# Prompt attention: TensorE takes its steps in pairs instead of one by one

### What does this kernel compute?

```python
def fox_block(q, k, v, fq, fk, q_pos, k_pos):
    s = jnp.einsum('bqhd,bkhd->bhqk', q, k) * (HEAD_DIM ** -0.5)
    s = s + jnp.swapaxes(fq, 1, 2)[..., :, None] - jnp.swapaxes(fk, 1, 2)[..., None, :]
    mask = (k_pos[None, :] <= q_pos[:, None])[None, None]
    p = jax.nn.softmax(jnp.where(mask, s, -jnp.inf), axis=-1)
    return jnp.einsum('bhqk,bkhd->bqhd', p.astype(v.dtype), v)
```

### What does the change do?

The generator takes two steps at a time. In an even step it gives both transposes, then both scores with the exponentials that follow each, then the values of the first step; in an odd step only the values of the second step (and whatever else that step had) are left. The buffers, the leads (`LEAD` 23, `AHEAD` 3) and every instruction stay as they were.

```diff
@@ -996,13 +996,18 @@
     for s in range(PAIR):
         b, kt = TURNS_OF[s % SLOTS]
         blk = NB * (s // SLOTS) + b
-        if s + AHEAD - 1 < end:
-            yield "rest", s + AHEAD - 1, 0
-        if s + AHEAD < end:
-            yield "turn", s + AHEAD, 0
-        if s + LEAD < end:
-            yield "score", s + LEAD, 0
-        yield from exponentials(s + LEAD - 1, last)
+        if s % 2 == 0:
+            if s + AHEAD - 1 < end:
+                yield "rest", s + AHEAD - 1, 0
+            for n in (s + AHEAD, s + AHEAD + 1):
+                if n < end:
+                    yield "turn", n, 0
+            if s + AHEAD < end:
+                yield "rest", s + AHEAD, 0
+            for n in (s + LEAD, s + LEAD + 1):
+                if n < end:
+                    yield "score", n, 0
+                yield from exponentials(n - 1, last)
         yield "values", s, 0
```

### Where does the old version spend its time?

One profiled execution on the slowest core, in us unless ns is written; L12 is line 12 of the kernel. 1 busy time (PEld: TensorE's weight loads), 2 busy tenths in 40 slices (PEclk: granted clock), 3 DMA queues, 4 the chain that ended last, 5 costly groups with the idle time before them and its releaser, 6 DMA issues. The chain is left out here.

```text
span 3511.3 us, 61012 instructions
## 1 busy us (share of the span) xinstructions
PE 3187.4 (91%) x22604; PEld 2932.6 (84%) x22604; DVE 1989.2 (57%) x3345; ACT 1445.7 (41%) x2433; POOL 268.0 (8%) x273
## 2 busy tenths in 40 slices
PE   4999997589999999786895999999999999999997
PEld 2999997168877788554785999999999999999997
DVE  4656663568887789443563445454445445454443
ACT  2344442068877788333232323323232322323231
POOL 0000001011111111110000000020002000020001
PEclk7999998689999999898997999999999999999999
DMA  5566565844343431696777322252223322242221
GB/s 189 200 224 239 204 226 172 283 106 118 82 117 82 116 82 35 200 327 216 201 224 234 104 84 84 86 183 87 86 90 138 131 84 84 93 176 94 85 84 38
DMA packets 350295, 499.23 MB, mean 142 GB/s; under 512 B 24944, under 2 KB 282488, under 8 KB 343481
## 3 DMA queue, kind: packets, MB, share of 16 engines
q1 hardware_dynamic: 338253, 453.81, 41.3%
q0 software_dynamic: 11904, 43.79, 3.4%
HBM read 377.14 MB, written 107.95 MB: 138 GB/s over the span
## 5 line engine op out<-in xcount | busy, mean ns | idle before, releaser
L2272 PE MATMUL c_psu<-c_hT,c_up_hi 128*128 128x272 f32 x4096 | 682.7, 289 | 29.3 <-DVE c_up_lo L2194 19.8
L2272 PEld LDWEIGHTS c_psu<-c_hT,c_up_hi 128*128 128x128 f32 x4096 | 582.8, 189 | 30.5 <-DVE c_up_lo L2194 20.2
L2214 DVE TENSOR_TENSOR c_ffT<-c_ffT,c_psd 128x544 f32<-128x544 f32 x512 | 369.4, 721 | 398.3 <-PE c_psd L2289 392.0
L2154 ACT ACTIVATE c_relu<-c_psu 128x544 f32<-128x544 f32 x128 | 80.0, 625 | 997.3 <-PE c_psu L2272 997.3
L2289 PE MATMUL c_psd<-c_a_hi,c_dn_hi 128*128 128x272 f32 x2048 | 423.7, 288 | 3.6 <-DVE c_ffT L2214 3.6
L2272 PE MATMUL c_psu<-c_hT,c_up_lo 128*128 128x272 f32 x2048 | 425.6, 289 | 0.0
L2289 PE MATMUL c_psd<-c_a_hi,c_dn_lo 128*128 128x272 f32 x2048 | 423.9, 288 | 0.0
L2289 PE MATMUL c_psd<-c_a_lo,c_dn_hi 128*128 128x272 f32 x2048 | 422.2, 288 | 0.0
L632 PE MATMUL p_psm<-p_whi,p_hT_hi 128*128 128x384 f32 (+1 forms) x952 | 323.4, 340 | 16.8 <-DVE p_wlo L525 9.9
L2289 PEld LDWEIGHTS c_psd<-c_a_hi,c_dn_hi 128*128 128x128 f32 x2048 | 322.0, 188 | 4.5 <-DVE c_ffT L2214 3.4
L2289 PEld LDWEIGHTS c_psd<-c_a_lo,c_dn_hi 128*128 128x128 f32 x2048 | 321.9, 189 | 0.0
(11 more groups left out here) (234 smaller groups left out, 5206.8 us busy)
## 6 DMA issues: line engine op xcount, KB each, us to landing
c_up_raw<-in_w_up_dram SPq DMA_DIRECT2D x64, 1024.0 KB, 5.5
c_dn_raw<-in_w_down_dram SPq DMA_DIRECT2D x64, 1024.0 KB, 4.7
p_raw<-in_w_in_dram SPq DMA_DIRECT2D x24, 1536.0 KB, 7.2
s_krows<-in_cache_k_dram SPq DMA_DIRECT2D x16, 1536.0 KB, 6.7
s_vrows<-in_cache_v_dram POOLq DMA_DIRECT2D x16, 1536.0 KB, 7.6
o_wm<-in_w_mod_dram SPq DMA_DIRECT2D x16, 1024.0 KB, 6.9
q_split<-p_split SPq DMA_DIRECT2D x34, 384.0 KB, 2.3
k_split<-p_split SPq DMA_DIRECT2D x34, 384.0 KB, 2.4
```

The costliest lines, as they stand in the source:

```text
L2154: act.activation(r[:, g, :].rearrange("p (h n) -> p h n", h=2), ps_u[g][:, :, 0:HW], ACT.Relu).then_inc(relu_done, 1)
L2214: dve.tensor_tensor(out, out, ps_d[d % 2][:, :, 0:HW], ALU.add).then_inc(dn_free, 1)
L2272: last = pe.matmul(ps_u[g][:, half, 0:HW], w[p][:, k, f], x[:, k, half * HW:(half + 1) * HW], start=(k == 0 and j == 0), stop=(k == KT - 1 ...
```

### How fast was the old version?

| | |
|---|---|
| median time | 3521.11 us |
| the profiled execution | span 3511.3 us |
| prompt attention, first transpose of probabilities to last | 741.9 to 1428.6 us |
| TensorE, VectorE, ScalarE busy over the span | 91%, 57%, 41% |
| `prepare` copies on ScalarE, `a_qT` and `a_kT` (L1209) | 594 and 598 ns each |
| `low` on VectorE (L1285), x480 | 601 ns each |
| mean granted TensorE clock over the span | 0.954 |

### Faster or slower?

New time over old: 1.0519, so slower.

The paired kernel took 3704.53 us (median of four runs, 3696.61 to 3709.71) against 3522.97 us before in the same session: 181.6 us more, a ratio of 1.0519 with a 95% interval of 1.0496 to 1.0542. It is slower.

What follows compares the result with a forecast made beforehand. The prediction took TensorE, busy 99 of 100 us in attention, to set the pace, with VectorE and ScalarE close behind. Waits of 42 + 18 us less 24 us of gain made 36 us slower: 3557 us, range 3490 to 3600.

Steps and rivals of the forecast that it cites:

- The mechanism: In attention, a pair's second copy waits for step s's values, after two transposes and two scores; exponentials and `prepare` copy queue behind.
- before `prepare` (42 us): In pairs with two `prepare` steps, TensorE waits 1.4 us in the mean, three times in each of ten heads: 42 us.
- at a block's start (18 us): First transpose of each head's last block waits behind a copy and two or three exponentials: about 1.5 us, twelve times, 18 us.
- The gain, 0.1 us a pair and 24 us in all: On TensorE in attention, halving the switches saves 0.1 us a pair; 240 pairs give back 24 us.
- the price of a switch: On TensorE, a switch between transposes and matmuls was claimed to cost about 0.08 us.
- The strongest way to the other side: ScalarE's idle time absorbs the waits; regrouping saves 48 us less 15 us of waits, 3488 us; faster by over 0.3%: 0.22.
- VectorE did not cap anything: Middle case in attention: VectorE, at 91%, caps the gain and both cancel; chance of within 0.3%: 0.13.

### Why was the prediction right in direction and wrong in size?

The main cause: the paired order makes ScalarE, which works strictly in order, ask too early for things that the same pair makes later. Its second copy needs the buffer that the pair's first values free (191 us of waiting in the stage), and its second exponential needs a reduction of the same pair (151 us once a fifth buffer takes the first wait away). The next pair's copies stand behind either, VectorE's rests behind the copies, TensorE's transposes behind the rests. Moving only ScalarE's exponentials, to older rows and between the two copies, brought the kernel from 3704.5 to 3573.4 us, 128 of the 181.6 us lost; at most some 20 of them, as an estimate, are TensorE's granted clock in the stage, 0.98 instead of 0.96. In the unpaired kernel, asking for each exponential one score earlier cost 131 us by itself. The two waits stand in for each other: a fifth buffer alone gave nothing back (195.5 us over the kernel before, with one VectorE operation some 50 us longer), exponentials one score later alone 38 us, both together 101 us.

The Trainium skill, "PSUM — Partial Sum Buffer", section "Engine vs sequencer instructions", says that ScalarE's, VectorE's and GpSimd's queues are strictly first in, first out. The runs agree: the same ScalarE instructions in another order are worth the 128 us.

- The forecast was slower, 3557 us in 3490 to 3600; measured were 3704.5 us, 105 us above the range. The direction was right, and one of the two waits behind it was the one given.
- The mechanism was named: the second copy waits for the values of step s, which stand behind two transposes and two scores, and the exponentials queue behind it. The step that failed is the price. The prediction let this wait cost TensorE time only before `prepare` (42 us) and at a block's start (18 us) and let all other pairs run at TensorE's pace, that is, at no cost. In the trace ScalarE stood before its copy 157 times, 1.2 us in the mean (191.0 / 157), in ordinary pairs too, and 128 of the 181.6 us came back when ScalarE's order alone was changed. That VectorE at 91% and ScalarE at 87% busy had little room to make it up is argued, not shown.
- The second wait, of an exponential for a reduction of its own pair, was not seen. The generator takes each exponential one score after the score that ends its row. Unpaired, that was one step later; behind a pair's second score it is the exponential of the pair's first score.
- The two terms that were priced were of the right order: TensorE stood 58 us before the transposes of `prepare` in the stage, 37 of them for a copy of `prepare` and 21 with no releaser that the profile shows (predicted 42), and 7 us on its matmuls for the exponentials of a block (predicted 18). They are part of the same chain of waits and can't be added to it.
- The gain, 0.1 us a pair and 24 us in all, is not there: an undisturbed pair takes 2.72 us, two full steps 2.74 us. The second score matmul does start 0.08 us sooner, but eight transposes in a row take 0.07 us more than two sets of four. The prediction read the 0.08 us as the price of a switch. Worked out from the starts, they are none: behind transposes the first score starts as much sooner as the second starts later.
- The strongest way to the other side, that ScalarE's 13% of idle time absorbs the waits, failed: ScalarE's idle time in the stage was not used up but grew from 118 to 283 us (687.1 - 569.2 and 865.7 - 582.8). VectorE did not cap anything either; its busy share fell.

What stays open: some 45 to 58 us of the loss remained in the best three orders, and no run isolates them. With the exponentials between the two copies (53.2 us over the kernel before) ScalarE still waited 93 us for the first values. A rest between VectorE's two reductions then took away the 24 us that these waited for each other and gave 8 us, inside the intervals. With a fifth buffer and the exponentials at the end of the even step (57.6 us over) the wait for the buffer was 8 us, but the exponentials waited 67 us for reductions. With a fifth buffer and the exponentials one score later ScalarE had neither wait, and 76 to 80 us were left, but there one VectorE operation took some 50 us more behind GpSimd's.

### What carries over to other kernels?

When steps are grouped on one engine, go through every other engine's order and ask, for each instruction that waits, whether what it waits for is now made later in the same group: a lead of one step shrinks to none for half of them. Count the buffers for the group's order, not for the step's, and put work that is ready between two instructions of which the second must wait. When a wait is taken away and nothing comes back, look for the wait that stood behind it and take away both. And look at an undisturbed stretch of the engine that is to gain: here one pair beside two steps, start to start, tells that the grouping was worth next to nothing.

### What did the runs show of the hardware that was not expected?

A tiny VectorE operation can take as long as the GpSimd operation that it starts behind. In the paired kernel with five buffers (VectorE's timeline, then GpSimd's):

```profile
1308.18 1.19 DVE L1320 TENSOR_TENSOR a_inv<-a_inv 128x4 fp32r<-128x4 f32 x1
```

```profile
1308.09 1.27 POOL L1201 TENSOR_TENSOR a_out<-a_out,a_both 64x512 f32<-64x512 f32 x1 [6.29 <-DVE a_both L1302]
```

Four elements per partition took 1.19 us; the two ended together, at 1309.37 and 1309.36. Over the stage the operation cost, in this kernel, in the one with five buffers and the exponentials at the end of the even step, and in the one with four buffers and transposes one step at a time:

```profile
L1320 DVE TENSOR_TENSOR a_inv<-a_inv 128x4 fp32r<-128x4 f32 x48 | 56.4, 1176 | 1.6
```

```profile
L1322 DVE TENSOR_TENSOR a_inv<-a_inv 128x4 fp32r<-128x4 f32 x48 | 8.9, 186 | 1.6
```

```profile
L1322 DVE TENSOR_TENSOR a_inv<-a_inv 128x4 fp32r<-128x4 f32 x48 | 42.5, 885 | 0.0
```

In the paired kernel with four buffers it took 7.9 us (164 ns each) and began 0.03 us ahead of GpSimd's. So it is the order that counts, not the fifth buffer: up to 50 us of VectorE's time. What that costs the kernel was not isolated. The operation reads both inputs from SBUF. The rests, which read one of theirs from PSUM, were not stretched: with five buffers the full-width ones that began during a GpSimd operation took 680 ns in the mean, the others 683. The Trainium skill, "SBUF — State Buffer", section "Terms", says that VectorE and GpSimd share a pair of ports, held exclusively for a whole instruction, while the loser is blocked; the rows of the stretched operation agree.

A VectorE reduction that reads the result of the one right before it starts some 0.26 us late: 24.3 us over 92 such cases in the stage of the paired kernel. In the unpaired order a rest stands between them, and this wait isn't there.
